# A bound of three gathers under way in a decoder trunk with expert retrieval

**Profiler page.** The page is one execution under the profiler, slowest core; times in us unless marked ns, Lnnn a source line. Parts: engine busy times, 40 slices in busy tenths (PEclk is TensorE's granted clock), DMA queues, the critical chain, the costliest instruction groups (busy, mean ns, idle before and its releaser), DMA issues.

```text
span 1758.1 us, 14465 instructions
## 1 busy us (share of the span) xinstructions
PE 1485.2 (84%) x4023; PEld 682.5 (39%) x4023; DVE 1113.9 (63%) x2713; ACT 358.9 (20%) x916; POOL 1061.8 (60%) x1111
## 2 busy tenths in 40 slices
PE   7999998849988786899988887969888969787878
PEld 3467745325432222444433532423333523222223
DVE  3343317686777676767687667767685777666640
ACT  1022210212222221221121221221121221111111
POOL 1011004567777777767666577757677577777773
PEclk9975589979999999999899998999998999999999
DMA  5120206999999999999999999999999899999995
GB/s 174 72 96 0 95 1 224 352 416 410 396 420 418 412 416 416 379 417 418 417 419 417 418 417 419 414 418 411 418 418 416 347 420 412 419 420 419 420 420 221
DMA packets 184126, 616.74 MB, mean 351 GB/s; under 512 B 19275, under 2 KB 20811, under 8 KB 184054
## 3 DMA queue, kind: packets, MB, share of 16 engines
q0 software_dynamic: 152064, 553.72, 77.9%
q1 hardware_dynamic: 31990, 62.17, 9.4%
HBM read 614.77 MB, written 1.05 MB: 350 GB/s over the span
## 4 chain that ended last, share of the span: by engine, by line
DMA 28%; POOL 20%; PE 13%; DVE 12%; issue 10%; ACT 0%; DVEq 0%; POOLq 0%
DMA arena<-peer_u,idx 21%; POOL arena L603 19%; PE bank L882 8%; DMA arena<-peer_v,idx 6%; DVE arena L1592 5%; PE bank L681 3%; DMA wring<-gla_w_in 1%; PE bank L856 1%; DVE pairs L1574 1%; DVE pairs L1577 1%; DVE picked L1578 1%; DVE best_j L1540 0%; DVE pairs L1536 0%; DVE best L1539 0%; DVE pairs L1551 0%
## 5 line engine op out<-in xcount | busy, mean ns | idle before, releaser
L882 PE MATMUL bank<-arena 128*128 128x512 f32 x1944 | 951.9, 626 | 237.7 <-DMA arena<-peer_v,idx 182.4
L1592 DVE CUSTOM_DVE_ANT_0 arena<-arena,bank 128x1024 f32<-128x1024 f32 x528 | 633.4, 1218 | 356.6 <-DMA arena<-peer_u,idx 353.2
L603 POOL DMA_INDIRECT arena<-peer_u,idx x528 | 523.1, 991 | 268.9 <-issue 120.9
L882 PEld LDWEIGHTS bank<-arena 128*128 128x128 f32 x1944 | 354.7, 195 | 794.3 <-DMA arena<-peer_v,idx 406.4
L603 POOL DMA_INDIRECT arena<-peer_v,idx x528 | 509.2, 964 | 171.0 <-issue 144.3
L681 PE MATMUL bank<-wring,hT 128*128 128x512 f32 (+5 forms) x604 | 259.8, 585 | 3.1 <-DMA wring<-gla_w_in 2.8
L1187 ACT ACTIVATE arena<-con,wgt 128x128 f32<-128x128 f32 x486 | 155.7, 391 | 269.1 <-DVE wgt L1620 157.1
L681 PEld LDWEIGHTS bank<-wring,hT 128*128 128x128 f32 (+1 forms) x604 | 108.4, 181 | 148.2 <-issue 140.9
L1176 ACT ACTIVATE gl<-dots 128x16 f32<-128x16 f32 x33 | 7.1, 216 | 529.9 <-DVEq L1610 529.9
L568 POOL TENSOR_TENSOR small<-small,con 128x1 f32<-128x1 f32 (+2 forms) x12 | 7.9, 660 | 139.4 <-DVEq L1358 90.0
L581 POOL COPY arena<-gws 128x288 f32 x16 | 8.9, 554 | 112.0 <-PE bank L744 95.2
(11 more groups left out here) (155 smaller groups left out, 957.3 us busy)
## 6 DMA issues: line engine op xcount, KB each, us to landing
wring<-gla_w_in SPq DMA_DIRECT2D x12, 2048.0 KB, 19.1
arena<-peer_u,idx POOLq DMA_INDIRECT x528, 7.3
arena<-peer_v,idx POOLq DMA_INDIRECT x528, 7.4
wring<-gla_w_out SPq DMA_DIRECT2D x4, 2048.0 KB, 18.4
wring<-peer_w_query SPq DMA_DIRECT2D x4, 2048.0 KB, 18.1
wring<-attn_w_in SPq DMA_DIRECT2D x2, 2048.0 KB
wring<-attn_w_out SPq DMA_DIRECT2D x2, 2048.0 KB, 7.6
gws<-peer_w_query SPq DMA_DIRECT2D x2, 2048.0 KB, 10.3
```

The source lines that it names most:

```text
L603: nc.gpsimd.indirect_dma_start(out=ring[:, slot, :], out_offset=None, in_=table.rearrange("l e d -> (l e) d"), in_offset=bass.IndirectOffs ...
L882: last = nc.tensor.matmul(yacc[:, 512 * i:512 * i + 512], wdiag[:, k, :], vrow[:, v_slot(g, k), 512 * i:512 * i + 512], start=first, stop= ...
L1592: v.tensor_tensor_reduce(out=rows, in0=rows, in1=xnow, scale=1.0, scalar=0.0, op0=ALU.mult, op1=ALU.add, accum_out=dots[:, g % 2, k:k + 1] ...
```

**Starting point.**

- time, median of 3 runs: 1766.47 us (1765.91 to 1767.86)
- profiled execution, its own time: 1760.43 us
- its span in the trace: 1758.1 us
- TensorE matmul busy: 1485.2 us, 84%
- VectorE busy: 1113.9 us, 63%
- GpSimd busy: 1061.8 us, 60%
- gathers: 1056 (528 of each table), 553.72 MB with all that is on their queue
- loads on SyncE's queue: 62.17 MB

**Task.**

```python
def peer_ffn(h, w_query, sub_keys, expert_u, expert_v):
    ...
        s = jnp.einsum('thpd,pnd->thpn', q, sub_keys).astype(jnp.float32)
        top_s, top_i = lax.top_k(s, k)
        ...
        best_s, best_j = lax.top_k(cand_s.reshape(tb, PEER_HEADS, k * k), k)
        idx = jnp.take_along_axis(cand_i.reshape(tb, PEER_HEADS, k * k), best_j, axis=-1)
        gate = jax.nn.softmax(best_s, axis=-1)
        u = expert_u[idx]
        act = jax.nn.gelu(jnp.einsum('thkd,td->thk', u, xb).astype(jnp.float32))
        w = (gate * act).astype(xb.dtype)
        return jnp.einsum('thk,thkd->td', w, expert_v[idx])
```

**Modification.** GpSimd keeps a list of the gathers in the order in which it issues them. Before each gather from the fourth on it waits, after the waits on the slot, until the gather three places earlier in that list has landed. The helper `wait_landed`, which VectorE and TensorE use before they read a slot, is there already. Nothing else differs.

```diff
+            issued = []
+
             def gather(kind, g, k):
 
                 layer = GATHERED[g][0]
...
                     wait_second_used(pool, (n - V_RING) // TOPK, (n - V_RING) % TOPK)
+
+                if len(issued) >= 3:
+                    wait_landed(pool, *issued[-3])
+                issued.append((kind, g, k))
                 table, ring, landed = ((io["peer_u"], urow, u_in), (io["peer_v"], vrow, v_in))[kind]
```

**Outcome.** Change in run time: +38.7%.

| | before | after |
|---|---|---|
| time, median | 1765.79 us (1761.15 to 1767.86, now of 10 runs) | 2447.95 us (2442.76 to 2457.13, of 9 runs) |
| profiled execution / its span | 1760.43 / 1758.1 us | 2445.01 / 2443.1 us |

The kernel is slower by a factor of 1.387 (95% interval 1.385 to 1.389), 682 us. The same rows are gathered; they come more slowly. The first view is the gather's line after the change, which answers to the earlier trace rows.

A forecast was written before the change was run, and what follows sets the result against it. The prediction took the bound of three gathers under way to set the pace: (4.5 us landing + 0.30 us) / 3 = 1.6 us per gather, 1690 us for all, 233 us more; 1766 + 233 = 2000 us, range 1870 to 2120 us.

The forecast's parts named there:

- The reissue: On GpSimd, between a landing and the next issue: the prediction put 0.30 us, the gap between two gathers.
- The landing: From a gather's issue until its rows have landed: taken as 4.5 us with three under way, between 4.1 and 6.3.
- Its own figure for the first 24 us: DMA engines at the start, no weights moving: about 300 GB/s while the queue is short, over 400 once full.
- The weight loads: Weight transfers beside the gathers: said to lengthen some landings, which can no longer be hidden; no size given.
- waits on ring slots: GpSimd's waits for a free slot in the rings of 7 and 10: would mostly vanish, cancelling the weight loads.
- The floor that the prediction gave: Gathers at the shortest landing, 4.1 us, plus 0.3: 1.47 us each, 1549 us for all, 92 us more.
- How many were under way before: Gathers in flight before the change: 7.4 us median landing over 1.38 us per gather, about 5.4.
- The strongest case for no change: Landings almost all queueing, shrinking to about 3.8 us, so three still feed the engines: 1766 us; within 0.2% had chance 0.03.

**Why the direction was right and the size was wrong.**

The main cause, shown by runs: three gathers under way are too few to cover the time from one issue to the issue that its landing allows. GpSimd sat idle for 847 us until a gather landed, where it had no such wait before, and 92% of the gathers started within 0.79 us of the landing three places back. That cycle takes 6.12 us, 5.30 us to the landing and 0.82 us to the next issue, so a gather goes out every 2.04 us instead of every 1.38 us, and 1056 of them take 694 us longer; the kernel took 682 us longer. With the bound alone set to 2, 4, 6 and 16 in place of 3, the kernel took 3086.8, 2108.7, 1777.6 and 1764.7 us. The last is the time without any bound, so a wait instruction that finds its gather landed costs nothing that can be measured; only the holding back does.

The mechanism was forecast as it was found, and so was the direction: one third of a landing and a reissue (the time from a landing to the issue that it allows) per gather, all of it on the path that sets the end. The step that failed is the size of the two terms of that sum: 4.5 + 0.30 us were put in, and 5.30 + 0.82 us were measured.

- **The reissue.** The prediction took the 0.30 us that stand between two gathers that follow each other freely. Those have no landing to wait for. From a landing to the start of the gather that it lets go, the trace after the change has 0.76 us in the median and 0.82 us in the mean. That is (0.82 - 0.30) / 3 x 1056 = 183 us. The 0.06 us between mean and median, 0.06 / 3 x 1056 = 21 us, are about all that other delays, such as a slot not yet free, add.
- **The landing.** The prediction took 4.5 us with three under way; it was 5.30 us: 0.80 / 3 x 1056 = 282 us. The 4.5 us are what two under way took, and in the trace before the change the very first gather, with none ahead of it, took 4.46 us. The prediction had put them a little above the shortest landing in that trace, 4.1 us, which is that of a gather with little ahead of it. Its own figure for the first 24 us, about 300 GB/s while the queue was short, pointed higher: at that rate a gather of 0.524 MB takes 1.75 us and the kernel 1766 + (1.75 - 1.38) x 1056 = 2157 us, still 291 us short. It was left out of the sum. (The reading that went with it, over 400 GB/s once the queue is full, does not hold: five of the six slices over 400 lie where no more than three gathers were under way.)
- **The weight loads, which are a part of that.** The prediction let landings lengthened by weight loads cancel against waits on ring slots that would mostly vanish. After the change the 130 gathers during whose flight SyncE's queue moved packets took 6.66 us in the mean, the other 926 took 5.10 us; so 0.19 of the 0.80 us go with the weight loads, 0.19 / 3 x 1056 = 67 us. Nothing was left to cancel it: the sum put 1690 us for 1056 gathers in place of the whole 1457 us from the first gather to the last, and the waits on slots are inside the 1457.

Together 183 + 282 = 465 us, against the 448 us by which 2000 us was short of 2448. The floor that the prediction gave, (4.1 + 0.3) / 3 = 1.47 us for a gather, was wrong in the same way: with 0.76 us for the reissue it is (4.1 + 0.76) / 3 = 1.62 us, a little more than the 1.6 us that the prediction took for the likeliest case. Its range of 1870 to 2120 us was built around that.

- **How many were under way before.** The prediction worked out 5.4 from the median landing, 7.4 us. The mean counts here, and it is 9.9 us, since landings run up to 23.7 us: 9.9 / 1.38 is about 7.2 under way. It did not enter the sum, but it would have said that three is further from the old state.
- **The strongest case for no change** was that landings are nearly all queueing and shrink to 3.8 us with three under way. They do shrink, but to 5.30 us, and even with two under way to 4.50; the shortest single one there is 3.8 us. The very first gather after the change, with none ahead of it, took 4.51 us: a large part of a landing is there without a queue.
- **The figure of the Trainium skill.** The Trainium skill, "DMA: Bandwidth & Descriptors", section "Anatomy of one DMA — SWDGE (gpsimd) path", gives about 2.0 us plus the bytes at 436 GB/s for one such DMA. For 0.524 MB that is an estimate of 3.2 us, by which three under way would have been enough, (3.2 + 0.82) / 3 = 1.34 us against 1.38, and the time 1766 us. The trace agrees for the shortest landing with three if it is counted from the end of the issue (3.1 us; 4.0 us from its start), and not for what sets the pace: the mean is 5.30 us from the start, and it grows with the number under way.

Still open is what the 0.76 us from a landing to the gather that it lets go consist of. With a 0.56 us instruction of GpSimd put between the wait and the gather (the kernel then took 2550.6 us), that instruction started 0.13 us after the landing in the median, and the gather 0.88 us after it where it had been 0.76. So the wait itself is over by 0.13 us and GpSimd can work in the rest of that time; most of the 0.76 us belongs to the start of the gather. The trace puts it down to no wait ("issue"), and no run took it apart.

**What to carry to other kernels.**

In these runs a bound on transfers under way cost next to nothing while the number, times the time that a gather takes at full pace, was above a landing plus a reissue: with six 6 x 1.38 = 8.3 us against 6.96 + 0.76 = 7.7, and 1777.6 us against 1765.8. Below that the time rose steeply: with four 5.5 us against 5.95 + 0.76 = 6.7, and 2108.7 us. Work the cycle out with a landing and a release measured under that load: the shortest landing and the gap between free issues are both too small. Where a row gives the rate at a short queue, divide the bytes by it as a second way to the same sum; here that came nearer (2157 us) and was still short. Before you count how often an engine waited for a landing, look at how long: idle time that is no more than the gap between free issues is not a hold.

**What the runs showed of the hardware.**

The engines' own time for a gather grew as fewer were queued. From the page, the gathers' queue took 1.30 us of each engine per gather without a bound, 1.31 with six, 1.47 with four, 1.59 with three and 1.66 with two. In the records of the 4 KB packets the median is 159 ns in all of these runs, but the mean is 161 ns without a bound, 198 with three and 206 with two: a few packets are much slower (one in twenty over 474 ns with three under way). On engines that had been idle, packets of the first gather took up to 1.0 us before the change and 1.2 us after, which fits a slow first packet each time an engine has run dry; that was not tested by itself. The 16 parts of one gather end 1.3 us apart in the mean with three under way, and the gather has landed only with the last of them.

TensorE's granted clock was lower the fewer gathers were under way: a mean of 0.93 of 2.4 GHz before, 0.855 with three and 0.768 with two, a mix of the two levels of 2.4 and 1.2 GHz. TensorE waited longer for rows in these runs, and a mixing matmul took 719 ns in the mean with three, where it had been 626. Part 5 of the page, before and after (the last number is its wait for rows of the second table, 182.4 and 645.3 us):

```profile
L882 PE MATMUL bank<-arena 128*128 128x512 f32 x1944 | 951.9, 626 | 237.7 <-DMA arena<-peer_v,idx 182.4
L888 PE MATMUL bank<-arena 128*128 128x512 f32 x1944 | 1130.9, 719 | 715.2 <-DMA arena<-peer_v,idx 645.3
```

The slower matmuls go with the longer time and can explain little of it: delays other than the landing and its usual 0.76 us add about 21 us of the 682.
